# Two attention loops: the value product a unit later in a bank of its own, scores in a ring of three banks, ahead of the projection

## Chip, cores and metric

The kernel runs on one core of a Trainium2 chip. The metric is the time on the device in microseconds (us), the median of several runs.

## What is computed

A trunk of two layers over 256 prompt tokens and 512 sample tokens, model width 1024, all in float32. Each layer is an attention and then a routed mixture of experts, with residual adds. The two attentions are all that the change touches:

```python
def _mla(h, ...):        # attention A, layer 0: 16 heads, q and k of 96, v of 64
    proj = h @ w_in      # c_q (384), c_kv (256), k_r (32)
    q = _rms(c_q) @ w_uq; kv = _rms(c_kv) @ w_ukv   # rotary on 32 of q, and on k_r
    ...
def _gqa_axial(h, ...):  # attention B, layer 1: 16 query heads, 8 kv heads of 128
    proj = h @ w_qkv     # q and k get an RMS norm and a rotary per head
    ...
def one_block(qi):       # both: prompt attends to prompt, sample to sample
    sc = einsum(qi, k) * scale
    p = softmax(sc)
    return einsum(p, v)
```

## The kernel before

The program runs its blocks one after the other with a barrier between them: attention A (`mla_block`), output projection and router (`output_block`), experts (`moe_block`), then attention B (`gqa_block`), output and experts again, and a last norm. Every engine has its own in-order instruction stream, and all order between engines is by semaphores written out by hand.

**Groups and units.** Each attention loop has eight groups of two heads (in B with the one kv head that they share). A group is six units, here u0 to u5: `UNITS = [(0,0),(0,1),(2,0),(4,0),(2,1),(4,1)]`, first query tile and head. A unit is 256 queries (two tiles j = 0, 1 of 128) of one head; u0 and u1 are prompt units with 256 keys, the others sample units with 512. Units are numbered on as n. Most operands are split in a high part (fp32r) and the rest, a low part, so a product takes three matmuls.

**A unit's path.** `pe_scores` (TensorE, queries by keys), `dve_max` (VectorE: row maxima and their negatives), `act_exp` (ScalarE: exponentials with row sums), `dve_rinv` (VectorE: reciprocals), `pool_scale` (GpSimd: probabilities times reciprocals), `pe_turn` (TensorE: transposes into PSUM bank T[j]), `act_high` and `dve_low` (high and low parts out of T), `pe_pv` or `pe_pv_stacked` (TensorE: value product oT), and the output copy: in B `act_out` (ScalarE), in A `low_values` (ScalarE) and then `out` (VectorE), which adds the halves. SyncE stores the output to DRAM.

**Order in a step.** In the step of unit n TensorE issues turn(n), a piece of the next group's projection, the value product of n, and scores(n+2). ScalarE: high(n), exponentials (n+1), the piece's copies, the output copy (n), in A then the splits of the weights of two groups ahead. VectorE: low(n), reciprocals (n+1), the piece's work, in A `out`(n), maximum (n+2), splits. GpSimd: scaling (n+1), then staging in A or the tile's normalisation in B.

**The projection in between.** In A it has six pieces, p = 0 to 5: keys, queries and values of the next group; VectorE rotates the queries of four of them (lines 707 to 714). In B it is one token tile t = 0 to 5 at each unit: `project` (24 matmuls), `projected` (ScalarE copies it, squares it), `squared` (VectorE), `tile` (GpSimd: power, normalisation, table), `rotate` (VectorE), `turn` (TensorE: three transposes of the normalised tile, line 1259), `turned` (parts of the result). Each tile's `turn` comes one unit after its `project`; tile 5's in u0 of the group that it belongs to, behind that step's own `project`. Scores of u2 need all six tiles.

**PSUM.** Eight banks of 512 float32 a partition: four hold scores (two units by two tiles), two are T[0] and T[1], two hold the projection. The value product oT lies in half of T[1], so the turn of tile j = 1 waits for `out_done` of the unit before.

**SyncE in B** issues, group by group, the weight loads of two groups ahead and then the stores of a group; after the stores of group 6 it waits for the last projection and loads `w_o_b` (8 MB), then stores group 7.

## Time and profile before

| what | value |
|---|---|
| median of 3 runs | 2383.52 us (2380.80 to 2385.99) |
| the profiled execution's own time | 2383.84 us |
| its span, first to last instruction | 2382.1 us |
| mean granted TensorE clock | 0.955 |
| busy: TensorE, VectorE, ScalarE, GpSimd | 90%, 70%, 56%, 30% of the span |

PE is TensorE's matmuls, PEld its weight loads, DVE VectorE, ACT ScalarE, POOL GpSimd, SP SyncE. The engines overlap, so shares do not add up. The clock is a share of full speed. "[idle before <- X]" in a timeline means that the engine stood idle so long, and that X ended the wait. A matmul's length includes the time in which it drains, so lengths of matmuls in a row overlap.

### The profile page before, as it was taken

The numbers are of one execution on the slowest core, as the hardware profiler recorded it, in microseconds if no ns is written. First come the engines' busy times: TensorE is split into PE (matmuls) and PEld (weight loads), VectorE is DVE, ScalarE is ACT, GpSimd is POOL, SyncE is SP. The second block draws the span as 40 slices with busy tenths as digits, with TensorE's granted clock in tenths as the row PEclk, the third lists the DMA queues.
The fourth block names the chain that finished last, engine by engine and source line by source line (L and its number), as shares of the span: only waits on it lengthen the run. The fifth ranks groups of instructions, "written<-read, shape, count | busy, mean of one in ns | idle before, by whom it ended". The sixth has DMA issues, their size and how long they took to land. (4 is left out here: it accounts for less than half of the span.)

```text
span 2382.1 us, 31773 instructions
## 1 busy us (share of the span) xinstructions
PE 2147.7 (90%) x10404; PEld 1611.0 (68%) x10404; DVE 1666.1 (70%) x1944; ACT 1337.5 (56%) x1678; POOL 719.6 (30%) x622
## 2 busy tenths in 40 slices
PE   8898887969999999985899999959959999999993
PEld 5566665747777777764688888848847777777772
DVE  3577774578888888864566666543268888888883
ACT  3366653147777777753444445442117777777772
POOL 1243331012332333215445444420001333234222
PEclk9899998979999999997999999979979999999997
DMA  7000004859999999935111111053279999999973
GB/s 267 2 13 12 12 13 137 294 207 385 377 383 391 387 377 387 393 97 155 43 49 52 50 49 51 14 218 108 71 271 356 391 376 386 395 379 381 388 293 128
DMA packets 183868, 520.39 MB, mean 218 GB/s; under 512 B 13088, under 2 KB 66080, under 8 KB 183520
## 3 DMA queue, kind: packets, MB, share of 16 engines
q1 hardware_dynamic: 176608, 494.05, 55.3%
q0 software_dynamic: 7168, 25.17, 4.5%
q8 instruction: 51, 0.84, 0.2%
q14 instruction: 41, 0.34, 0.0%
HBM read 481.43 MB, written 37.75 MB: 218 GB/s over the span
## 5 line engine op out<-in xcount | busy, mean ns | idle before, releaser
L1887 DVE TENSOR_TENSOR m_w_lo<-s_raw,m_w_hi 128x2048 fp32r<-128x2048 f32 x384 | 865.8, 2288 | 144.8 <-ACT m_w_hi L1836 143.3
L1836 ACT ACTIVATE m_w_hi<-s_raw 128x2048 fp32r<-128x2048 f32 x384 | 731.4, 1917 | 175.6 <-PE m_ps_down L1932 77.1
L1807 POOL DMA_INDIRECT acc<-m_ye,m_row_scatter x32 | 47.0, 1470 | 688.3 <-ACT m_ye L1853 688.3
L1930 PE MATMUL m_ps_gate<-m_w_hi,m_xeT_hi 128*96 128x512 f32 x512 | 205.8, 402 | 3.8 <-DVE m_xeT_lo L1893 3.8
L1930 PE MATMUL m_ps_down<-m_w_hi,m_hidT_hi 128*96 128x512 f32 x512 | 203.7, 398 | 3.8 <-DVE m_hidT_lo L1893 3.8
L1932 PE MATMUL m_ps_gate<-m_w_hi,m_xeT_lo 128*96 128x512 f32 x512 | 204.0, 399 | 0.0
L1932 PE MATMUL m_ps_down<-m_w_hi,m_hidT_lo 128*96 128x512 f32 x512 | 204.0, 398 | 0.0
L1930 PE MATMUL m_ps_up<-m_w_hi,m_xeT_hi 128*96 128x512 f32 x512 | 203.8, 398 | 0.0
L1932 PE MATMUL m_ps_up<-m_w_hi,m_xeT_lo 128*96 128x512 f32 x512 | 202.5, 396 | 0.0
L1931 PE MATMUL m_ps_gate<-m_w_lo,m_xeT_hi 128*96 128x512 f32 x512 | 202.4, 395 | 0.0
L1931 PE MATMUL m_ps_down<-m_w_lo,m_hidT_hi 128*96 128x512 f32 x512 | 202.3, 395 | 0.0
L1931 PE MATMUL m_ps_up<-m_w_lo,m_xeT_hi 128*96 128x512 f32 x512 | 200.6, 392 | 0.0
L1803 POOL COPY m_row_scatter<-s_row_of 96x1 uint32 (+1 forms) x32 | 177.7, 5554 | 50.2 <-DMA acc<-m_ye,m_row_scatter 50.2
L1246 PE MATMUL b_ps_projected<-b_w_hi,b_xnT 128*128 128x512 f32 x384 | 158.6, 413 | 0.9 <-DVE b_w_lo L1142 0.9
L1248 PE MATMUL b_ps_projected<-b_w_hi,b_xnT_lo 128*128 128x512 f32 x384 | 154.2, 402 | 0.0
L1247 PE MATMUL b_ps_projected<-b_w_lo,b_xnT 128*128 128x512 f32 x384 | 154.0, 401 | 0.0
L316 POOL TENSOR_TENSOR a_probs<-a_probs,a_rinv 128x512 f32<-128x512 f32 (+1 forms) x96 | 84.2, 897 | 173.0 <-DVE a_rinv L337 173.0
L316 POOL TENSOR_TENSOR s_raw<-s_raw,b_rinv 128x512 f32<-128x512 f32 (+1 forms) x96 | 88.4, 942 | 151.3 <-DVE b_rinv L337 151.3
L1637 PE MATMUL o_ps_y<-o_w_lo,o_oT_hi 128*128 128x512 f32 x288 | 115.1, 400 | 0.0
L1081 ACT ACTIVATE s_raw<-b_ps_projected 128x384 f32<-128x384 f32 x48 | 23.6, 493 | 156.6 <-PE b_ps_projected L1248 156.6
L1930 PEld LDWEIGHTS m_ps_down<-m_w_hi,m_hidT_hi 128*96 128x96 f32 x512 | 83.3, 163 | 40.2 <-DVE m_hidT_lo L1893 4.2
L1930 PEld LDWEIGHTS m_ps_gate<-m_w_hi,m_xeT_hi 128*96 128x96 f32 x512 | 83.4, 163 | 38.2 <-DVE m_xeT_lo L1893 4.4
(239 smaller groups left out, 4490.3 us busy)
## 6 DMA issues: line engine op xcount, KB each, us to landing
s_raw<-in_w_gate SPq DMA_DIRECT2D x128, 1024.0 KB, 7.8
s_raw<-in_w_up SPq DMA_DIRECT2D x128, 1024.0 KB, 7.5
s_raw<-in_w_down SPq DMA_DIRECT2D x128, 1024.0 KB, 8.1
s_raw<-in_w_qkv_b SPq DMA_DIRECT2D x16, 512.0 KB, 5.1
s_raw<-in_w_qkv_b SPq DMA_DIRECT2D x32, 256.0 KB, 5.8
s_raw<-in_w_o_b SPq DMA_DIRECT2D x1, 8192.0 KB, 23.0
acc<-o_x SPq DMA_DIRECT2D x12, 512.0 KB, 2.9
xn<-o_xn SPq DMA_DIRECT2D x12, 512.0 KB, 3.0
```

The source lines that it names most:

```text
L316: pool.tensor_tensor(part, part, self.rinv[:, unit % 2, j:j + 1].to_broadcast([P, nk * P]), ALU.mult).then_inc(self.scaled, 1)
L1246: pe.matmul(out, xnT[:, k, at], w_hi[:, slot, k, :], start=(k == 0), stop=False)
L1247: pe.matmul(out, xnT[:, k, at], w_lo[:, slot, k, :], start=False, stop=False)
L1248: last = pe.matmul(out, xnT_lo[:, k, at], w_hi[:, slot, k, :], start=False, stop=(k == KD - 1))
L1637: pe.matmul(y_ps[:, n, :], high, w_lo[:, k, cols], start=False, stop=False)
L1803: pool.tensor_copy(row_scatter[:, :], shared.row_of[:, bass.ds(e, 1)]).then_inc(scatter_rows_ready, 1)
L1807: pool.indirect_dma_start(out=io.acc, out_offset=bass.IndirectOffsetOnAxis(ap=row_scatter[:, :], axis=0), in_=ye[:, :], in_offset=None, co ...
L1836: act.activation(hi[:, split, :, :].rearrange("p k n -> p (k n)"), raw[:, slot, :], ACT.Copy).then_inc(hi_ready, 1)
L1887: dve.tensor_tensor(lo[:, split, :, :].rearrange("p k n -> p (k n)"), raw[:, slot, :], hi[:, split, :, :].rearrange("p k n -> p (k n)"), A ...
L1930: pe.matmul(out[:, cols], left_hi[:, k, :], hi[:, split, kk, cols], start=(k == 0), stop=False)
L1931: pe.matmul(out[:, cols], left_hi[:, k, :], lo[:, split, kk, cols], start=False, stop=False)
L1932: last = pe.matmul(out[:, cols], left_lo[:, k, :], hi[:, split, kk, cols], start=False, stop=(k == KD - 1))
```

## The change

It does four things in both loops. The value product gets a PSUM bank of its own (`oT_bank`), and the value product of unit n is issued in the step of unit n+1, behind turn(n+1); its output copies move along. The scores have three banks in place of four, used in turn, (2 * unit + j) % 3, so the scores of tile j wait for the exponentials three tiles back. Where the two tiles of a unit lie in banks 2 and 0 (u1 and u4), the maximum is two instructions. The scores are issued ahead of the projection piece, the exponentials and maxima one place earlier, and in B the turn of tile 5 moves to the head of u0's step. Cut to its core (`+` and `-` as usual; the same moves on ScalarE and VectorE that follow from these are shown for both loops):

```diff
-        self.S = s.psum("scores", [P, 2, 2, SAMPLE])
+        self.S = s.psum("scores", [P, 3, SAMPLE])
+        self.oT_bank = s.psum("oT", [P, SAMPLE])
-        self.oT = self.T[:, 1, 0:2, :]
+        self.oT = self.oT_bank[:, 0:2 * P].rearrange("p (j n) -> p j n", j=2)
+    def score_bank(self, unit, j):
+        return (2 * unit + j) % 3
 def pe_scores / pe_scores_of_parts:
-        wait(pe, self.exp_done, 2 * n - 2)
         for j in range(2):
+            wait(pe, self.exp_done, 2 * n + j - 2)
 def pe_turn:
-            if j == 1:
-                wait(pe, self.out_done, n)
 def pe_pv / pe_pv_stacked:
         pe.wait_ge(self.low_done, 2 * n + 2)
+        wait(pe, self.out_done, n)
 def dve_max:
+        if unit % 3 == 1:
+            for j in range(2):
+                last = dve.tensor_reduce(self.rowmax[:, unit % 2, j:j + 1], self.S[:, self.score_bank(unit, j), 0:nk * P],
+                                         AX.X, ALU.max)
+        else:
+            first = self.score_bank(unit, 0)
+            last = dve.tensor_reduce(self.rowmax[:, unit % 2, :], self.S[:, first:first + 2, 0:nk * P], AX.X, ALU.max)
 mla_block, scalar, before the loop and in a step:
             core.act_exp(act, 0, 0)
+            core.act_exp(act, 1, 1)
                     core.act_high(act, n, unit)
-                    if not (last and unit == NU - 1):
-                        core.act_exp(act, n + 1, (unit + 1) % NU)
-                    if not last:
-                        piece(g + 1, 1 - slot, unit)
-                    low_values(g, n, unit)
+                    if not (first and unit == 0):
+                        low_values(n - 1, (unit - 1) % NU)
+                    if unit == 0 and not first:
+                        piece(g, slot, NU - 1)
+                    if unit and not last:
+                        piece(g + 1, 1 - slot, unit - 1)
+                    if not (last and unit >= NU - 2):
+                        core.act_exp(act, n + 2, (unit + 2) % NU)
                     split_by_unit(split, g, unit)
 mla_block, vector, in a step:
-                    core.dve_low(dve, n, unit)
                     if not (last and unit == NU - 1):
                         core.dve_rinv(dve, n + 1, (unit + 1) % NU)
-                    if not last:
-                        piece(g + 1, 1 - slot, unit)
-                    out(g, n, unit)
+                    core.dve_low(dve, n, unit)
                     if not (last and unit >= NU - 2):
                         core.dve_max(dve, n + 2, (unit + 2) % NU)
+                    if unit:
+                        out(g, unit - 1)
+                    elif not first:
+                        out(g - 1, NU - 1)
+                        piece(g, slot, NU - 1)
+                    if unit and not last:
+                        piece(g + 1, 1 - slot, unit - 1)
                     split_by_unit(split, g, unit)
 mla_block, tensor, piece(g, p), then in a step:
-                wait(pe, piece_dve, g * 4 + [-1, 0, 1, 2, 2, 3][p])
+                wait(pe, piece_dve, g * 4 + [0, 0, 1, 2, 2, 3][p])
                     core.pe_turn(pe, n, unit, shared.ident[:, :])
-                    if not last:
-                        piece(g + 1, unit)
-                    ... value product of unit
+                    if unit:
+                        value_product(g, slot, unit - 1)
+                    elif not first:
+                        value_product(g - 1, 1 - slot, NU - 1)
                     ... scores of unit + 2
+                    if not last:
+                        piece(g + 1, unit)
 gqa_block, scalar, in a step:
+                    if unit == 0:
+                        turned(g, slot, TILES - 1, core.proj)
                     core.act_high(act, n, unit)
+                    if unit:
+                        core.act_out(act, g, n - 1, unit - 1)
+                    elif not first:
+                        core.act_out(act, g - 1, n - 1, NU - 1)
+                    if not (last and unit >= NU - 2):
+                        core.act_exp(act, n + 2, (unit + 2) % NU)
                     ... projected, turned, split_high as before
-                    core.act_out(act, g, n, unit)
 gqa_block, vector, in a step:
-                    core.dve_low(dve, n, unit)
                     if unit == 0:
                         rotate(g * NU + TILES - 1, TILES - 1)
                     ... dve_rinv(n + 1); turned(g, slot, TILES - 1) in u0
+                    core.dve_low(dve, n, unit)
+                    if not (last and unit >= NU - 2):
+                        core.dve_max(dve, n + 2, (unit + 2) % NU)
+                    if unit and not last:
+                        rotate(g * NU + NU + unit - 1, unit - 1)
                     ... squared, low_values, turned; the maximum no longer behind them
 gqa_block, tensor, before the loop and in a step:
                 if i == TILES + 1:
                     scores(0, 0, 0)
-                    scores(0, 0, 1)
                 if i >= 3:
                     turn(0, i - 3, first_turns)
+            scores(0, 0, 1)
-                    core.pe_turn(pe, n, unit, shared.ident[:, :])
-                    if not last:
-                        project(g + 1, 1 - slot, unit)
                     if unit == 0:
                         turn(g, TILES - 1, core.proj)
-                    elif not last:
-                        turn(g + 1, unit - 1, core.proj)
-                    core.pe_pv(pe, n, unit, ...)
+                    core.pe_turn(pe, n, unit, shared.ident[:, :])
+                    if unit:
+                        value_product(n - 1, slot, unit - 1)
+                    elif not first:
+                        value_product(n - 1, 1 - slot, NU - 1)
                     ... scores of unit + 2
+                    if not last:
+                        project(g + 1, 1 - slot, unit)
+                        if unit:
+                            turn(g + 1, unit - 1, core.proj)
 both, behind the loops: the value product and the output copy of the last unit
```

Besides, the blocks' first parts take other PSUM tiles for their work (`core.S[:, 0:2, :]` for the input norm, `core.S[:, 2, :]` and `core.oT_bank` for `c_ps`).

## Rows read from the trace of the kernel before

**Rows 1.** Busy by stretch: PE, PEld, DVE, ACT, POOL, clock, DMA, GB/s.
```profile
135.00:345.00 210.00, 188.03 (x1088) 143.05 (x1088) 162.70 (x362) 131.66 (x337) 79.28 (x115) 1.00 0.06 12
345.00:377.00 32.00, 21.34 (x99) 14.28 (x97) 16.86 (x40) 14.64 (x39) 9.33 (x10) 0.89 0.06 13
1160.00:1547.00 387.00, 377.35 (x2057) 318.38 (x2057) 244.64 (x548) 184.72 (x463) 184.24 (x207) 1.00 0.14 44
1547.00:1593.00 46.00, 27.95 (x150) 23.59 (x148) 17.68 (x40) 16.90 (x44) 12.02 (x13) 0.81 0.51 200
```

**Rows 2.** Waits of TensorE in attention A: us, times, longest.
```profile
PE a_ps_probsT L250 <- DVE a_out L758: 14.0, 18, 1.1
PE a_ps_probsT L271 <- DVE a_probsT_lo L345: 6.8, 15, 0.7
```

**Rows 3.** Waits of TensorE in attention B: us, times, longest.
```profile
PE b_ps_scores L235 <- DVE b_qkT_lo L1183: 8.2, 7, 1.2
PE b_ps_projected L1259 <- DVE b_normed L1174: 1.4, 6, 0.2
```

**Rows 4.** Timeline of TensorE in A: start, length, instruction, idle before.
```profile
140.30 0.72 PE L250 MATMUL a_ps_probsT<-s_ident,a_probs 128*128 128x128 f32 x4
...
144.94 0.38 PE L250 MATMUL a_ps_probsT<-s_ident,a_probs 128*128 128x128 f32 x2
146.01 0.41 PE L250 MATMUL a_ps_probsT<-s_ident,a_probs 128*128 128x128 f32 x2 [0.68 <-DVE a_out L758]
...
345.35 0.72 PE L250 MATMUL a_ps_probsT<-s_ident,a_probs 128*128 128x128 f32 x4
```

**Rows 5.** Timeline of VectorE, then ScalarE, in attention A.
```profile
226.43 1.23 DVE L325 TENSOR_REDUCE a_rowmax<-a_ps_scores 128x2 f32<-128x1024 f32 x1 [0.74 <-PE a_ps_scores L222]
...
227.87 1.28 DVE L345 TENSOR_TENSOR a_probsT_lo<-a_ps_probsT,a_probsT_hi 128x512 fp32r<-128x512 f32 x2
...
229.81 0.69 DVE L707 TENSOR_TENSOR a_qr<-a_ps_projected,a_rope_T 32x512 f32<-32x512 f32 x1
...
341.17 0.69 DVE L325 TENSOR_REDUCE a_rowmax<-a_ps_scores 128x2 f32<-128x512 f32 x1
...
226.87 1.09 ACT L294 ACTIVATE a_probsT_hi<-a_ps_probsT 128x512 fp32r<-128x512 f32 x2 [1.72 <-PE a_ps_probsT L250]
228.13 0.69 ACT L284 ACTIVATE a_probs<-a_ps_scores,a_negmax 128x512 f32<-128x512 f32 x1 [0.17 <-DVE a_negmax L329]
```

**Rows 6.** Timeline of TensorE at the two loops' starts.
```profile
104.91 1.26 PE L250 MATMUL a_ps_probsT<-s_ident,a_probs 128*128 128x128 f32 x4 [3.34 <-POOL a_probs L316]
...
1157.58 0.69 PE L250 MATMUL b_ps_probsT<-s_ident,s_raw 128*128 128x128 f32 x2 [1.86 <-POOL s_raw L316]
```

**Rows 7.** Timeline around B's last boundary: TensorE, GpSimd, VectorE.
```profile
1547.14 0.49 PE L1259 MATMUL b_ps_projected<-s_ident,b_normed 128*128 128x128 f32 x3
...
1553.04 0.55 PE L1259 MATMUL b_ps_projected<-s_ident,b_normed 128*128 128x128 f32 x3 [2.85 <-DVE b_normed L1174]
...
1550.92 1.00 POOL L1042 TENSOR_TENSOR s_raw<-b_normed,b_tables 128x384 f32<-128x384 f32 x1
...
1543.21 0.61 DVE L1170 TENSOR_TENSOR s_raw<-b_normed,b_tables 128x192 f32<-128x192 f32 x2
...
1551.44 0.95 DVE L1170 TENSOR_TENSOR s_raw<-b_normed,b_tables 128x192 f32<-128x192 f32 x2
```

**Rows 8.** Slices of 1 us at the loops' starts; clock after POOL.
```profile
110.00:111.00 1.00, 1.00 (x4) 0.54 (x3) 0.35 (x1) 0.93 (x3) 0.00 (x0) 0.63 0.00 0
1152.00:1153.00 1.00, 0.00 (x0) 0.00 (x0) 0.97 (x3) 1.00 (x2) 0.86 (x1) 0.50 0.00 0
1162.00:1163.00 1.00, 1.00 (x6) 0.83 (x5) 0.00 (x0) 0.00 (x0) 0.00 (x0) 0.98 0.48 129
```

**Rows 9.** Timeline of SyncE's queue, then ScalarE, in B's last group.
```profile
1549.86 0.43 SPq L1008 DMA_DIRECT2D s_raw<-in_w_o_b  x1
...
1573.63 0.39 ACT L305 ACTIVATE s_raw<-b_ps_probsT 128x256 f32<-128x256 f32 x1 [8.46 <-DMA o_b<-s_raw]
```

More of the change, by code:

```diff
@@ L221, in pe_scores @@
         for j in range(2):
-            last = pe.matmul(self.S[:, unit % 2, j, 0:nk * P],
+            wait(pe, self.exp_done, 2 * n + j - 2)
+            last = pe.matmul(self.S[:, self.score_bank(unit, j), 0:nk * P],
                              qT[0:self.dk, q_index, (tile + j) * P:(tile + j + 1) * P],
@@ L227, in pe_scores_of_parts @@
     def pe_scores_of_parts(self, pe, n, unit, high, low, q_index, k_index):
-        wait(pe, self.exp_done, 2 * n - 2)
         key, nk = keys_of(unit)
@@ L233, in pe_scores_of_parts @@
         for j in range(2):
-            queries, out = slice((tile + j) * P, (tile + j + 1) * P), self.S[:, unit % 2, j, 0:nk * P]
+            wait(pe, self.exp_done, 2 * n + j - 2)
+            queries, out = slice((tile + j) * P, (tile + j + 1) * P), self.S[:, self.score_bank(unit, j), 0:nk * P]
             pe.matmul(out, high[0:self.dk, q_index, queries], high[0:self.dk, k_index, keys], start=True, stop=False)
@@ L267, in pe_pv_stacked @@
         pe.wait_ge(self.low_done, 2 * n + 2)
+        wait(pe, self.out_done, n)
         for k in range(nk):
@@ L283, in act_exp @@
         for j in range(2):
[L284 removed]
+            act.activation(self.probs[:, unit % 2, j, 0:nk * P], self.S[:, self.score_bank(unit, j), 0:nk * P], ACT.Exp,
                            bias=self.negmax[:, unit % 2, j:j + 1], scale=self.scale,
@@ L324, in dve_max @@
         wait(dve, self.negmax_done, n)
-        dve.tensor_reduce(self.rowmax[:, unit % 2, :], self.S[:, unit % 2, :, 0:nk * P], AX.X,
-                          ALU.max).then_inc(self.rowmax_done, 1)
+        if unit % 3 == 1:
[5 more added lines that the diff above has]
+            last = dve.tensor_reduce(self.rowmax[:, unit % 2, :], self.S[:, first:first + 2, 0:nk * P], AX.X, ALU.max)
+        last.then_inc(self.rowmax_done, 1)
         dve.wait_ge(self.rowmax_done, n + 1)
@@ L630, in _, with low_values @@
             core.act_exp(act, 0, 0)
-            def low_values(g, n, unit):
+            core.act_exp(act, 1, 1)
+            def low_values(n, unit):
                 act.wait_ge(core.pv_done, n + 1)
@@ L750, in _, with out @@
             core.dve_rinv(dve, 0, 0)
-            def out(g, n, unit):
+            def out(g, unit):
+                n = g * NU + unit
                 head = UNITS[unit][1]
@@ L856, in scores, with value_product @@
                 core.pe_scores(pe, g * NU + unit, unit, qT, kT, 2 * slot + head, 2 * slot + head)
+            def value_product(g, slot, unit):
+                _, head = UNITS[unit]
+                pe.wait_ge(v_split, g * 2 + (1 if unit < 2 else 2))
+                core.pe_pv_stacked(pe, g * NU + unit, unit,
+                                   lambda t: V[:, slot, t, head, :, :].rearrange("p s n -> p (s n)"),
+                                   lambda t: V[:, slot, t, head, 0, :])
             for i in range(TILES + 1):
@@ L1224, in step @@
                             turned(g + 1, 1 - slot, unit - 1, core.proj)
-                    if not (last and unit >= NU - 2):
-                        core.dve_max(dve, n + 2, (unit + 2) % NU)
                     if unit in (2, 4) and not (isinstance(g, int) and g >= GROUPS - 2):
@@ L1267, in scores, with value_product @@
                                         head, 2)
+            def value_product(n, slot, unit):
+                core.pe_pv(pe, n, unit, lambda t: V[:, slot, t, :], lambda t: V_lo[:, slot, t, :])
             for i in range(TILES + 2):
@@ L1283, in step @@
                     n = g * NU + unit
-                    core.pe_turn(pe, n, unit, shared.ident[:, :])
-                    if not last:
-                        project(g + 1, 1 - slot, unit)
                     if unit == 0:
                         turn(g, TILES - 1, core.proj)
-                    elif not last:
-                        turn(g + 1, unit - 1, core.proj)
-                    core.pe_pv(pe, n, unit, lambda t: V[:, slot, t, :], lambda t: V_lo[:, slot, t, :])
+                    core.pe_turn(pe, n, unit, shared.ident[:, :])
[3 more added lines that the diff above has]
+                        value_product(n - 1, 1 - slot, NU - 1)
                     if unit < NU - 2:
```

36 lines of the change are left out of this document (14 added, 22 removed).

## Prediction

> **What bounds the kernel now.** I read the busy time by stretch first [rows 1]: the change touches only the two attention loops. In attention A (135 to 345 us: six of its eight groups) TensorE is busy 188.03 of 210 us at a granted clock of 1.00, in attention B (1160 to 1547 us) 377.35 of 387. So A has idle time on the engine with most work, B almost none, and each loop has a tail (345 to 377, 1547 to 1593) in which TensorE idles a third of the time. Then the list of who waited for whom, TensorE's part. In A two waits make up all of it [rows 2]: the second half of the turn waits for VectorE's `out` (the value product stands in bank T[1]), 14.0 us in 18 waits, and the value product for the low parts, 6.8 us in 15. In B [rows 3] it is the scores of u2 behind the split of the last tile, 8.2 us in 7, and 1.4 us. Last the timelines, for the lengths.
>
> A group of A takes (345.35 - 140.30) / 6 = 34.17 us [rows 4]. The waits are (14.0 + 6.8) / 6 = 3.47 us of it; each costs some 0.2 us more than its row, because TensorE's pipeline drains: the two transposes that start at 144.94 end by 145.32, and the row at 146.01 owns up to 0.68 although nothing was issued from about 145.14, which is 0.87. With 5.5 waits to a group that makes 3.47 + 1.1 = 4.6 us to be had.
>
> **The change in attention A.** (1) The value product has a bank of its own and comes a unit later: both waits of [rows 2] lose their cause, 4.6 us a group. (2) What comes back. VectorE is busy 162.70 us of 210 [rows 1], 26.5 us a group; the reduce of u1 and u4 is now two instructions, which I price by the difference of the two reduce rows [rows 5] (1.23 us for 1024 columns, 0.69 for 512: about 0.15 us fixed), so 26.8. TensorE without its waits needs 34.17 - 4.6 = 29.6. VectorE so has 2.8 us to spare, and loses it to order: it may not take the maximum before the scores of the same step, and in u3 its key split now waits for ScalarE's, which stands behind the exponentials that the same maximum released (two of 0.69 and a copy, about 1.9 us, less 0.4 of `out`: 1.5 idle). Then come u4 and u5, each with a rotation (three instructions of about 0.7, the first at 229.81), `out`, maximum, low parts (1.28), reciprocals and a split, about 5.5 us of VectorE [rows 5] where TensorE's mean step is 29.6 / 6 = 4.9. So VectorE is about 1 us late at the group's end: `out` of u4 holds the product of u5, and `out` of u5 that of u0. I put 1.0 + 0.7 us on these two. Bounds: 0, if VectorE catches up, and 3.6, if it becomes the pace itself (26.8 us of work plus that idle and its waits for scores, about 33). I take 1.7, so 2.9 us a group; over the seven groups that have projection pieces -20 us.
>
> (3) The last group has no pieces: from 345.35 to the end of the loop, 31 us, with TensorE busy 21.34 of the 32 us of that stretch [rows 1]. Before, the round of a unit was exponential, reciprocal, GpSimd's scaling, turn, high part, exponential. After, the scaling is a unit ahead, and the round is maximum (1.36 from 226.43 to the next instruction), exponentials (1.4), high parts (1.09), the second low part (0.7), maximum, 4.6, with hand-overs about 4.85 [rows 5]. Now it is 31 / 6 = 5.2 on the mean of short and long units, so some 5.7 for the four long ones: 0.85 x 4, and something at the end, where the last scaling starts earlier: -5 us (between 0 and -12, TensorE's whole idle time there).
>
> (4) The prologue: the scores of u1 now wait for the first exponential, and VectorE takes its second maximum before the first reciprocal. TensorE resumed at 104.91 [rows 6]; I add one small score, maximum and negation: +2 us (0 to 4). Attention A: -23.
>
> **The change in attention B.** (5) Its value product and scores move the same way, but there was little wait to remove: (8.2 + 1.4) / 7 = 1.4 us a group [rows 3], with two drains 1.8. To have scores of u2 ahead of the projection, the transposes of tile 5 move to the head of unit 0, and so out from behind a projection of eight times 0.7 us. What they wait for is the chain from the projection of tile 5 [rows 7]: ScalarE's copy and square, VectorE's sum and mean, then GpSimd's power, normalisation and multiply by the table (1550.92 to 1551.92), VectorE's crossed products and sum, and the transposes at 1553.04. The projection was through at 1547.14, where the next transposes were issued: 5.9 us. Before, the next projection hid this; it stood open only in the last group, where there is none (TensorE idle 2.85 us before 1553.04). After, TensorE has the 0.25 us of tile 4's transposes in it and then nothing: everything behind (turn, value product, scores, projection) is queued on the same engine. So 5.65 us idle instead of 1.8.
>
> In that row the crossed products took 0.95 us where the same pair otherwise takes 0.61 (1543.21): they started at 1551.44 beside GpSimd's multiply, which ended at 1551.92. Without that collision the chain could be 5.4 us, the lower bound of this term; I take 5.9, the only one measured. The Trainium skill, page "SBUF — State Buffer", section "Who interferes with whom", says that a VectorE instruction with two SBUF inputs and a GpSimd instruction that reads SBUF block each other whole, whichever issues first; by that rule the new order, which sets the pair free just as GpSimd's multiply begins, keeps the 5.9, and without it the sum below would be 3 us smaller. The trace agrees, with 0.95 against 0.61.
>
> (6) The clock. After a long idle stretch the granted clock is 0.50, the level of 1.2 GHz [rows 8]: in B's prologue it is down at 1152 and back at 1162, 4.4 us after dense work had begun again at 1157.58 [rows 6]; in A's prologue TensorE resumed at 104.91, after 3.34 us idle, and the clock came back in the slice from 110, some 5.5 us later. I take 4.4, which is from the same loop: half of that is lost, 2.2 us. Bounds: 0, if the clock stays, and 2.75.
>
> A boundary then costs 5.65 + 2.2 - 1.8 = +6.0 us. There are six of them (into groups 1 to 6): +36 us; bounds 6 x (5.15 - 1.8) = +20 and 6 x 6.6 = +40.
>
> (7) The seventh boundary leads into the last group, which another thing sets. The 8 MB load of `w_o_b` went out at 1549.86, once the store of the last unit of group 6 was issued, and the stores behind it landed only then: ScalarE stood 8.46 us until 1573.63 [rows 9], and some 19 us of chain followed to the loop's end [rows 1]. After, that store comes behind tile 5's transposes, a turn and a value product, about 9.5 us after the projection instead of 2.5, and so does the load: ScalarE is free 7 us later. But by then the last unit's scores and the turn of the one before are done, and I count 10 us of chain (output copy, half-clock product, exponential, scaling, turn, low part, product), not 19. Together -2 us (+5 to -8).
>
> (8) The prologue of B: the scores of u1 wait for the first exponential (after the table load), the second maximum goes ahead of the reciprocal and of two weight splits, and tile 5's transposes come before the first turn, after those splits: +2 us (0 to 5). More banks, other names of PSUM tiles and the moved `low_values` cost nothing: the same instructions, on ScalarE, which is busy 131.66 of 210 us. The number of DMAs is the same. Attention B: +36.
>
> **Sum.** -20 - 5 + 2 + 36 - 2 + 2 = +13 us on the profiled execution's 2383.84 us (its span is 2382.1; the median shown is 2383.52, so no correction is needed): 2397 us.
>
> **Rivals.**
> *The clock stays up at B's boundaries.* For it: A's tail, with TensorE idle a third of the time, has a mean above 0.50 (its row in [rows 1] says 0.89). Against it: both stretches of over 3 us in [rows 6, 8] lost it. Then a boundary is +3.85, B is +23 and the whole +0: 2384 us.
> *Nothing waits in attention A any more* (the other side): VectorE keeps up, TensorE alone sets the pace. By the starts of one group's instructions TensorE's bare work could be as low as 29.0, so 5.1 us x 7 = -36, the last group -12, prologue +2: -46 against +36, 2374 us. It decides from where A gives back more than 36 us. For it: VectorE's 26.8 is below 29. Against it: the order of u3 to u5 above.
> *VectorE becomes A's pace:* 33 us a group, -7 in all, last group -3, prologue +2, B +36: +28, 2412 us. For it: rotations that run beside GpSimd's scaling, and 26.8 us of work leave little for waiting. In this case the change doesn't do in A what it says.
>
> **Chances.** My forecast 0.50 (its own range 2389 to 2405), the clock 0.17, nothing waits in A 0.12, VectorE's pace 0.16, others between these 0.05. A measurement of this kernel can tell about 0.2%, 4.8 us, from no change. Faster takes the third case: 0.12. The same takes the clock case and the forecast's lower edge: 0.20. Slower the rest: 0.68. Leaving out half of each outer case, the range is 2377 to 2412.
>
> **What would show it.** In A: no wait of the turn for `out`, groups of about 31.3 us, TensorE's remaining waits at the value product for `out`, at u5 and u0. In B: a wait of line 1259's transposes for the normalised tile (`b_normed`) at each of seven boundaries, 5.6 us each, and the clock at 0.50 for some 4 us behind it; groups of 61.9 instead of 55.9 us. I am wrong if A's groups come near 29.5 or stay above 33, or if B's boundaries cost under 4 us.

## The result, and the profile after

The changed kernel takes 2401.24 us (2400.45 to 2403.61) where the kernel before takes 2384.76 us (2380.8 to 2386.0): a ratio of 1.0073, 95% interval 1.0059 to 1.0088. Forecast were 2397 us and slower; the range was 2377 to 2412. The profiled execution's own time is 2401.01 us, its span 2399.1 us, 17.0 longer than before.

Busy time by stretch of the changed kernel, columns as in [rows 1]; the stretches are A's steady groups, A's last group, B's steady groups, and B's end:

```profile
135.00:324.00 189.00, 179.57 (x1075) 142.93 (x1075) 159.91 (x372) 129.88 (x331) 73.76 (x112) 1.00 0.06 13
324.00:355.00 31.00, 21.35 (x104) 14.30 (x101) 19.41 (x44) 15.51 (x40) 9.34 (x10) 0.91 0.07 16
1140.00:1562.00 422.00, 389.35 (x2062) 329.33 (x2061) 266.74 (x560) 183.02 (x466) 209.99 (x205) 0.96 0.13 38
1562.00:1611.00 49.00, 26.72 (x143) 22.49 (x141) 17.39 (x39) 14.86 (x40) 12.18 (x13) 0.74 0.49 188
```

A has become shorter (steady groups end at 324 in place of 345) and is denser, 0.95 in place of 0.90 of TensorE. B has become longer, TensorE is busy 0.92 of it in place of 0.98, and its mean clock is 0.96 in place of 1.00. TensorE's waits say where (total us, times, longest), first in the whole span:

```profile
PE b_ps_projected L1290 <- DVE b_normed L1205: 37.7, 17, 5.3
...
PE a_ps_oT L276 <- DVE a_out L775: 15.9, 18, 2.5
...
PE b_ps_oT L263 <- ACT s_raw L310: 10.6, 1, 10.6
```

Line 1290 is 1259 of before, the transposes of a tile of B, line 276 A's value product. In A's six steady groups neither wait of [rows 2] is there any more; 8.8 us in 12 are left, at the value product for the output copy. In B all but 0.3 of the 8.2 us of [rows 3] have gone, and 37.7 us of waiting for a normalised tile have come, 35.6 of them at the seven boundaries between groups. The third row stands in B's last group. How much each part of the loops moved is read from timelines (start, length). TensorE in A:

```profile
106.49 1.26 PE L253 MATMUL a_ps_probsT<-s_ident,a_probs 128*128 128x128 f32 x4 [1.81 <-POOL a_probs L321]
...
136.64 0.60 PE L253 MATMUL a_ps_probsT<-s_ident,a_probs 128*128 128x128 f32 x4
138.14 0.35 PE L276 MATMUL a_ps_oT<-a_probsT_hi,a_V 128*128 128x256 f32 x1 [0.90 <-DVE a_out L775]
...
143.59 0.35 PE L276 MATMUL a_ps_oT<-a_probsT_hi,a_V 128*128 128x256 f32 x1 [0.35 <-DVE a_out L775]
...
323.74 0.60 PE L253 MATMUL a_ps_probsT<-s_ident,a_probs 128*128 128x128 f32 x4
```

The loop starts at 106.49 (104.91 in [rows 6]: +1.6); the turn of u0 of the second group stands at 136.64 and of the last at 323.74 (140.30 and 345.35 in [rows 4]). A group is (323.74 - 136.64) / 6 = 31.18 us, where it was 34.17. From the loop's start to the last group that is 217.25 us in place of 240.44: -23.2. What the last group makes of it is seen at the first matmul of the output projection of either layer. Its instructions in the kernel before (shortest/median/longest ns, first and last start):

```profile
L1636 PE MATMUL o_ps_y<-o_w_hi_own,o_oT_hi x192: 389/397/793, 387.4 to 1753.3; 128*128 128x512 f32 x192
...
L1636 PE MATMUL o_ps_y<-o_w_hi,o_oT_hi x96: 390/393/792, 1603.5 to 1739.4; 128*128 128x512 f32 x96
```

and in the changed one:

```profile
L1675 PE MATMUL o_ps_y<-o_w_hi_own,o_oT_hi x192: 389/397/794, 365.1 to 1771.2; 128*128 128x512 f32 x192
...
L1675 PE MATMUL o_ps_y<-o_w_hi,o_oT_hi x96: 390/392/793, 1622.2 to 1757.3; 128*128 128x512 f32 x96
```

Behind A the changed kernel is 387.4 - 365.1 = 22.3 us ahead, behind B 1622.2 - 1603.5 = 18.7 us late. B is followed at the transposes of tile 4, the last work before a boundary. Before the first boundary the kernel before has them at

```profile
1212.61 0.55 PE L1259 MATMUL b_ps_projected<-s_ident,b_normed 128*128 128x128 f32 x3 [0.24 <-DVE b_normed L1174]
```

and before the last at 1547.14 [rows 7]: 55.76 us a group. The changed kernel:

```profile
1192.07 0.55 PE L1290 MATMUL b_ps_projected<-s_ident,b_normed 128*128 128x128 f32 x3
...
1562.03 0.49 PE L1290 MATMUL b_ps_projected<-s_ident,b_normed 128*128 128x128 f32 x3
1567.83 0.90 PE L1290 MATMUL b_ps_projected<-s_ident,b_normed 128*128 128x128 f32 x3 [5.31 <-DVE b_normed L1205]
```

(1562.03 - 1192.07) / 6 = 61.66 us a group, +5.9. So the account, in us: A's start +1.6, its seven groups with projection -23.2, its last -0.7 (sum -22.3); from there to B's first boundary +1.8 (-20.5 at 1192.07); six boundaries +35.4 (+14.9 at 1562.03); B's last group +3.8 (+18.7); the rest -1.7. Sum +17.0.

One boundary, all engines, and below it the slices of 1 us there (the clock is the third column from the right):

```profile
1254.32 0.55 PE L1290 MATMUL b_ps_projected<-s_ident,b_normed 128*128 128x128 f32 x3
...
1257.81 0.99 POOL L1072 TENSOR_TENSOR s_raw<-b_normed,b_tables 128x384 f32<-128x384 f32 x1
1257.86 1.43 DVE L1201 TENSOR_TENSOR s_raw<-b_normed,b_tables 128x192 f32<-128x192 f32 x2 [1.31 <-POOL b_normed L1067]
1259.32 0.56 DVE L1205 TENSOR_TENSOR b_normed<-s_raw 128x384 f32<-128x384 f32 x1
...
1259.93 0.90 PE L1290 MATMUL b_ps_projected<-s_ident,b_normed 128*128 128x128 f32 x3 [5.07 <-DVE b_normed L1205]
```

```profile
1256.00:1257.00 1.00, 0.00 (x0) 0.00 (x0) 0.55 (x2) 0.00 (x0) 0.92 (x2) 1.00 0.00 0
1258.00:1259.00 1.00, 0.00 (x0) 0.00 (x0) 1.00 (x2) 0.00 (x0) 0.80 (x1) 0.50 0.00 0
1263.00:1264.00 1.00, 1.00 (x6) 1.00 (x6) 0.00 (x0) 0.00 (x0) 0.00 (x0) 0.50 0.00 0
1265.00:1266.00 1.00, 1.00 (x6) 0.80 (x5) 0.70 (x3) 0.30 (x2) 0.00 (x0) 1.00 0.06 16
```

TensorE stands 5.07 us between the transposes of tile 4 and those of tile 5, and works behind them at the clock's lower level, 0.50, for about 4.3 more; over the seven boundaries that stretch is 3.1 to 5.3 us. In the last group SyncE's queue and ScalarE:

```profile
1573.28 0.43 SPq L1038 DMA_DIRECT2D s_raw<-in_w_o_b  x1
...
1597.45 0.38 ACT L310 ACTIVATE s_raw<-b_ps_oT 128x256 f32<-128x256 f32 x1 [11.67 <-DMA o_b<-s_raw]
...
1610.83 0.38 ACT L310 ACTIVATE s_raw<-b_ps_oT 128x256 f32<-128x256 f32 x1 [3.06 <-PE b_ps_oT L265]
```

The load goes out 11.2 us behind the last transposes of tile 4 (2.7 before), and ScalarE stands 11.67 us for a store behind it (8.46 before, [rows 9]). The two stores that follow the load in SyncE's queue land 20.3 and 14.5 us after their issue, where 1.7 is usual.

### The profile page after: what moved, and what is told of

Same layout as the page of the kernel before. It is cut to its first block and busy times, and to the rows that moved or that the text cites. A ratio compares the mean times of both kernels' runs of the same rounds, so it can differ in the third digit from the quotient of the medians.

```text
span 2399.1 us, 31913 instructions
## 1 busy us (share of the span) xinstructions
PE 2149.1 (90%) x10404; PEld 1620.4 (68%) x10404; DVE 1687.2 (70%) x1976; ACT 1334.1 (56%) x1678; POOL 739.7 (31%) x622
## 5 line engine op out<-in xcount | busy, mean ns | idle before, releaser
L289 ACT ACTIVATE s_raw<-b_ps_scores,b_negmax 128x512 f32<-128x512 f32 (+1 forms) x96 | 58.4, 613 | 123.9 <-DVE b_negmax L340 123.8
L1970 PEld LDWEIGHTS m_ps_down<-m_w_lo,m_hidT_hi 128*96 128x96 f32 x512 | 83.4, 163 | 36.7
## 6 DMA issues: line engine op xcount, KB each, us to landing
s_raw<-in_w_o_b SPq DMA_DIRECT2D x1, 8192.0 KB, 23.7
```

The costliest lines, as they stand in the source:

```text
L289: act.activation(self.probs[:, unit % 2, j, 0:nk * P], self.S[:, self.score_bank(unit, j), 0:nk * P], ACT.Exp, bias=self.negmax[:, unit % ...
L1970: pe.matmul(out[:, cols], left_hi[:, k, :], lo[:, split, kk, cols], start=False, stop=False)
```

## Experiments

"Before's order" is the order in which the kernel before issues; the banks are the new ones in all of them.

**The two halves apart.** `a_only` leaves attention B in before's order. In tensor's step of B, and in the same way on the other engines:

```diff
 gqa_block, tensor, in a step (beside the changed kernel):
-                    if unit == 0:
-                        turn(g, TILES - 1, core.proj)
                     core.pe_turn(pe, n, unit, shared.ident[:, :])
-                    ... value_product(n - 1), scores(unit + 2)
                     ... project(g + 1, unit)
+                    if unit == 0:
+                        turn(g, TILES - 1, core.proj)
                     ... turn(g + 1, unit - 1)
+                    ... core.pe_pv(n), scores(unit + 2)
```

> Attention A as in the changed kernel; attention B issues everything in the order of the kernel before, but with the new banks (three for scores, one for the value product). Theory (A's gain and B's loss are separate, and B's loss is TensorE's stall at the transposes of tile 5, 5.07 us idle and 2.1 us of low clock per boundary): A's loop keeps its -22 us, B's groups go back to 55.9 us, nothing else moves: 2384.8 - 22 + 1 for B's prologue = 2364 us (2360 to 2368). Rival (the ring of three banks costs B its time, because scores of a unit must wait for exponentials of the unit before): B's groups stay above 59 us, the whole is over 2380.

Measured: 2361.32 us, 0.9908 (0.9892 to 0.9925) of the kernel before. B's groups are back at 55.78 us (tile 4's transposes from 1192.76 to 1527.45, six groups). The ring of three banks costs B's steady groups nothing.

`b_only` is the other half: attention A in before's order, B as changed. `core_only` has both in before's order, so that of the change only the banks are left, with the later scores of u1 in B's prologue that three banks ask for.

> Attention B as in the changed kernel; attention A in the order of the kernel before, with the new banks. Theory: B's groups 61.7 us as in the changed kernel, so +39 us in B beside the kernel that has the new banks alone; the whole is 2424 us less what the banks alone give A, which I put at 17 us: 2407 (2402 to 2425). Rival (B's loss hangs on where A's end leaves the clock or the transfers): B's groups differ from 61.7 by more than 1 us.

> Both attentions in the order of the kernel before; only the banks are new: the value product has its own, the scores have three. It tells which part of the change earns A's gain. Theory (the bank earns most of it: the second half of the turn no longer waits for the output copy, 14.0 us in six groups and some 0.2 us of drain for each of 18 waits; the value product's wait for the low parts, 6.8 us, stays): A's group 34.17 - 2.9 + 0.4 = 31.7 us, -17 us over seven groups, B as before: 2368 us (2364 to 2374). Rival (the product must come a unit later, or the wait only moves to the low parts): A's group over 33, 2378 us or more.

Measured: `b_only` 2428.78 us, 1.0183 (1.0162 to 1.0204); B's groups 61.63 us, as expected; the whole is above the expected 2402 to 2425, which counted a gain of 17 us from the banks. `core_only` 2386.15 us, 1.0007 (0.9997 to 1.0017): the banks alone earn nothing, and the expectation of 2368 fell with its theory. TensorE's waits in `core_only`, six groups of A:

```profile
PE a_ps_oT L276 <- issue: 22.4, 24, 1.8
```

The turn no longer waits for the output copy, but the product behind it now waits for the low parts: the row names no releaser, but each of the 24 products starts 0.10 us behind their end. These are 22.4 us where [rows 2] had 14.0 + 6.8; A's group is 34.45 us. Against `core_only` the order in B costs 42.6 us and the order in A gives back 24.8. The changed kernel, which has both, costs 15.1 more than `core_only`, where the two add up to 17.8: the halves are separate to within 3 us.

**Which part of A's order earns it.** `a_pv_late` keeps the product a unit late, but puts the scores behind the piece again; `a_scores_ahead` keeps the scores ahead, but puts the product back into its own unit. Both with B in before's order:

```diff
 mla_block, tensor, in a step, a_pv_late (beside a_only):
                     core.pe_turn(pe, n, unit, shared.ident[:, :])
                     value_product(g, slot, unit - 1)
-                    scores(g, slot, unit + 2)
                     piece(g + 1, unit)
+                    scores(g, slot, unit + 2)
 the same, a_scores_ahead (beside a_only):
                     core.pe_turn(pe, n, unit, shared.ident[:, :])
-                    value_product(g, slot, unit - 1)
                     scores(g, slot, unit + 2)
                     piece(g + 1, unit)
+                    value_product(g, slot, unit)
```

ScalarE's exponentials stand one unit ahead in the first, as before, and two in the second; the output copies go with the product, VectorE's maximum with the scores. In both, ScalarE's and VectorE's work on a piece is back in the piece's own unit, where `a_only` has it a unit behind TensorE's.

> Beside a_only: in attention A the value product stays a unit late in its own bank, but the scores go behind the projection pieces again, as in the kernel before; exponentials, maxima and rotations in the order before, output copy of the unit before. It tells whether the late product alone earns A's gain. Theory (it does: the product's wait for the low parts and the turn's wait for the output copy both go with it; the scores' place matters little): 2361 us, A's group 31.2 (2357 to 2367). Rival (the scores' place ahead of the pieces is needed, because VectorE's maximum and so its low parts come late): A's group over 32.5, 2370 us or more.

> Beside a_only, the counterpart to a_pv_late: in attention A the scores and the exponentials go ahead of the projection pieces as in the change, but the value product stands in its own unit, behind the piece, and its output copy with it. Theory (A's gain is that of the exponentials, which are now two units ahead of the turn, so that VectorE's low parts stand ahead of its maximum; a product behind the piece then finds its low parts ready): about as fast as a_only, 2361 us (2354 to 2368). Rival (both are needed, a product in its own unit waits for the low parts as it did before): 2372 us or more.

Measured: 2397.38 us, 1.0061 (1.0045 to 1.0078), and 2401.93 us, 1.0074 (1.0057 to 1.0091). Both theories fell: each of the two is slower than `core_only`, and `a_only` is 24.8 us faster than that. A's groups are 35.03 and 37.09 us, where `core_only` makes 34.45 and `a_only` 31.18. TensorE's waits in six groups, `a_pv_late`:

```profile
PE a_ps_probsT L253 <- POOL a_probs L321: 16.1, 48, 0.7
```

and `a_scores_ahead`:

```profile
PE a_ps_oT L276 <- DVE a_probsT_lo L356: 22.1, 12, 2.2
PE a_ps_oT L276 <- issue: 13.6, 18, 1.1
```

With scores late, the turn waits for the scaled probabilities. ScalarE's high parts wait there for the late product of the unit before (48.5 us in 31 waits in the same stretch), and the exponentials, the reciprocals and the scaling for the next turn stand behind them. With the product in its own unit it waits for the low parts; the rows that name no releaser are the same wait, each 0.10 us behind the end of the low parts. There VectorE comes to them late: ahead of them in its queue stand the piece's work and the output copy, and both wait for ScalarE, whose copies stand behind its exponentials. In the same stretch VectorE stood 40.0 us for ScalarE's copies of a piece and 20.0 for its half of the output copy. One such case in `a_scores_ahead`:

```profile
227.64 0.42 DVE L719 TENSOR_TENSOR a_qr<-a_ps_projected,a_rope_T 32x256 f32<-32x256 f32 x1 [3.21 <-ACT a_qT L597]
...
229.09 0.42 DVE L771 TENSOR_TENSOR a_out<-a_ps_oT,a_out 64x256 f32<-64x256 f32 x1
...
229.56 0.73 DVE L356 TENSOR_TENSOR a_probsT_lo<-a_ps_probsT,a_probsT_hi 128x256 fp32r<-128x256 f32 x2
...
230.39 0.35 PE L276 MATMUL a_ps_oT<-a_probsT_hi,a_V 128*128 128x256 f32 x1 [1.90 <-DVE a_probsT_lo L356]
```

So either order closes a round over several engines within one unit. That A's order as a whole earns the 24.8 us is shown, and that neither of these parts of it does. Which of its moves have to stand together is not: beside the product and the scores, `a_only` has the pieces' work a unit later, two thirds of VectorE's waits in `a_scores_ahead` are at that work, and no run moves it by itself.

**What is left in A.** `out_first` moves VectorE's output copy ahead of the maximum:

```diff
 mla_block, vector, in a step (beside a_only):
                     core.dve_low(dve, n, unit)
+                    out(n - 1)
                     core.dve_max(dve, n + 2, (unit + 2) % NU)
-                    out(n - 1)
```

> Beside a_only: in attention A VectorE makes the output copy of the unit before ahead of the maximum, not behind it. Theory (what is left of TensorE's waits in A, 16.0 us in 18, is VectorE coming late to the output copy): the waits at the value product shrink to under 5 us, A's group 31.2 - 1.2 = 30.0 us and the last group 2 us shorter: 2352 us (2348 to 2358). Rival (VectorE's work sets the pace, whatever its order, or the maximum is then late in the copy's place): waits move, 2359 to 2365 us.

Measured: 2360.35 us, 0.9903 (0.9887 to 0.9920), A's group 31.19 us: nothing gained, as the rival has it. The wait for the output copy is gone from the steady groups, and others have its place:

```profile
PE a_ps_scores L227 <- ACT a_probs L289: 3.1, 6, 0.6
PE a_ps_probsT L253 <- POOL a_probs L321: 1.4, 4, 0.3
```

**B's boundary.** `u0_mended` is the changed kernel with the projection of u0 alone put ahead of tile 5's transposes and the scores of u2:

```diff
 gqa_block, tensor, in u0 (beside the changed kernel; ScalarE and VectorE alike):
-                    turn(g, TILES - 1, core.proj)
                     core.pe_turn(pe, n, 0, shared.ident[:, :])
                     ... value_product(n - 1)
+                    project(g + 1, 1 - slot, 0)
+                    turn(g, TILES - 1, core.proj)
                     scores(g, slot, 2)
-                    project(g + 1, 1 - slot, 0)
```

> The changed kernel, but in the first unit of each group of B the projection goes ahead of the transposes of tile 5 and of the scores of u2, so that the chain of tile 5 is hidden again; all other units keep the new order. Theory: the stall and the low clock at the boundaries go (-7.2 us each), but the scores of u3, which need a bank that the exponentials of u2 set free, now come only a turn and a value product (2 us) behind the scores of u2, while maximum and exponentials take 3.2: 1.2 us of waiting a group, and the 1.2 us before the scores of u2 are back: B's group 56 to 57 us, the whole 2371 us (2364 to 2378). Rival (the new order of the other units costs B its time): groups over 59 us, over 2385.

Measured: 2377.9 us, 0.9972 (0.9959 to 0.9984), just inside the theory's range; the group is 58.70 us (tile 4's transposes from 1192.73 to 1544.91), above its 57 and below the rival's 59. TensorE's waits from B's first boundary on:

```profile
PE b_ps_scores L240 <- DVE b_qkT_lo L1215: 14.3, 7, 2.2
PE b_ps_projected L1294 <- DVE b_normed L1206: 5.4, 10, 3.5
PE b_ps_scores L240 <- ACT s_raw L289: 2.3, 4, 0.8
```

The stall of 5 us is gone, and with it 23 us of the whole. What took its place are the two waits that were named: 2.1 to 2.2 us at each boundary for the low parts of tile 5, larger than expected, and up to 0.8 for the bank, smaller. And at three of the six boundaries the clock fell (windows of B's first boundary, where it did, and of the second, where it did not):

```profile
1200.00:1210.00 10.00, 7.92 (x33) 6.09 (x32) 3.83 (x11) 3.69 (x11) 4.03 (x5) 0.83 0.51 147
1259.00:1270.00 11.00, 7.93 (x41) 6.12 (x40) 5.20 (x13) 3.69 (x11) 4.73 (x5) 1.00 0.52 160
```

These don't make up all of the 2.9 us by which a group is longer than in `a_only`; the rest was not traced.

**The clock's share.** `filler` keeps TensorE at work in the stall:

```diff
 gqa_block, tensor, in u0 (beside the changed kernel):
+                        if not first:
+                            pe.wait_ge(core.low_done, 2 * n)
+                            for i in range(38):
+                                pe.matmul(core.T[:, 0, 0:2, :], xnT[:, i % KD, 0:P], xnT[:, i % KD, 0:2 * P],
+                                          start=True, stop=True)
                         turn(g, TILES - 1, core.proj)
```

> The changed kernel, with 38 added matmuls of 256 columns (results never used) in front of the transposes of tile 5 in groups 1 to 7, so that TensorE works through most of the 5.07 us in which it stood; they need no data that is late, and 38 x 0.117 = 4.4 us of them end before the tile is ready. Theory (2.1 us of each boundary are the clock's: 4.2 us at 0.50 behind the stall): granted clock 1.00 over the boundaries, groups of 61.7 - 2.1 = 59.6 us, and over the six boundaries -12.6 us: 2388 us (2385 to 2392). Rival (the slow stretch behind the stall is not the clock's, or the added matmuls delay the tile's chain): 2400 us or more.

Measured: 2392.1 us, 1.0036 (1.0022 to 1.0051): 9.1 us less than the changed kernel, 0.1 us above the theory's range. The group is 59.97 us (tile 4's transposes from 1194.86 to 1554.66), 1.7 less. Slices of a boundary of `filler`:

```profile
1257.00:1258.00 1.00, 1.00 (x10) 1.00 (x10) 0.00 (x1) 0.00 (x0) 0.92 (x2) 1.00 0.00 0
...
1262.00:1263.00 1.00, 1.00 (x9) 0.95 (x9) 0.15 (x1) 0.08 (x1) 0.00 (x0) 1.00 0.00 0
```

The clock stays at 1.00. It is worth 1.7 us a boundary, the standing still the other 4.2 (59.97 - 55.76).

**The chain of tile 5.** `dve_multiply` takes away what runs beside VectorE's crossed products: VectorE makes GpSimd's product itself.

```diff
 gqa_block (beside the changed kernel):
 gpsimd, tile:
-                pool.tensor_tensor(straight[:, :, :], normed[:, t % 2, :, :], tables[:, t, 0, :, :], ALU.mult)
 vector, rotate, behind the two crossed products:
+                dve.tensor_tensor(straight[:, :, :], normed[:, t % 2, :, :], tables[:, t, 0, :, :], ALU.mult)
```

> The changed kernel, but in attention B VectorE also makes the product of the normalised tile with the first table, which GpSimd made beside VectorE's crossed products; GpSimd only normalises. Theory (the crossed pair of tile 5 takes 1.43 us at the boundary, where 0.63 is its length otherwise, because GpSimd's multiply runs beside it): the pair falls to 0.65 us, the added product takes about 0.6, so the chain and TensorE's stall of 5.07 us change by less than 0.4 us and the whole stays within 3 us of 2401. Rival (the pair is slow there for another reason, for instance ScalarE's or the DMAs' traffic): the pair stays above 1.2 us, the stall grows by the added product, 2405 us or more.

Measured: 2405.63 us, 1.0093 (1.0078 to 1.0108). VectorE and TensorE at a boundary of it:

```profile
1262.56 0.63 DVE L1197 TENSOR_TENSOR s_raw<-b_normed,b_tables 128x192 f32<-128x192 f32 x2 [1.31 <-POOL b_normed L1067]
1263.10 0.55 DVE L1199 TENSOR_TENSOR s_raw<-b_normed,b_tables 128x384 f32<-128x384 f32 x1
...
1264.37 0.90 PE L1288 MATMUL b_ps_projected<-s_ident,b_normed 128*128 128x128 f32 x3 [4.28 <-DVE b_normed L1203]
```

The pair falls from 1.43 to 0.63, as the theory says. The stall falls from 5.07 to 4.28, more than the 0.4 us of the theory, and the whole is 4.4 us longer, more than its 3. The group stays (tile 4's transposes from 1197.14 to 1566.41, 61.55 us): the transposes of tile 4 now wait 0.65 us there, where the changed kernel has 0.12, and those of tile 2 0.60 in place of 0.17. The 4 us more are not the boundaries': B's prologue, from its first projection to tile 5's transposes, takes 68.7 us (1072.05 to 1140.79) in place of 65.3 (1071.26 to 1136.53). VectorE's added products of six tiles lie in it; that they are the cause was not tried, and `after_load_act` below, which has none of them, takes 66.8 us for the same stretch.

**The load in B's last group.** ScalarE issues `w_o_b` on its own queue, with A changed and B in before's order (`load_act`), and in the changed kernel (`after_load_act`):

```diff
 gqa_block, sync:
-            sp.wait_ge(proj_done, NU * GROUPS)
-            sp.dma_start(shared.w_o_b, io.w_o_b[0].rearrange("(k p) n -> p k n", p=P))
 scalar, step, ahead of the units:
+                if last:
+                    act.wait_ge(proj_done, NU * GROUPS)
+                    act.dma_start(shared.w_o_b, io.w_o_b[0].rearrange("(k p) n -> p k n", p=P))
```

> Beside a_only: the 8 MB load of w_o_b is issued by ScalarE, on its own queue, at the head of B's last group; SyncE's queue holds the stores alone. Theory (the last group's stall, 8.46 us of ScalarE before and 11.67 us after the change, comes from stores queued behind the load on SyncE's queue): ScalarE no longer waits for a store there, TensorE's wait of 5.8 us goes, B's last group is 6 us shorter: 2355 us (2352 to 2358). Rival (the load fills the DMA engines, and the stores land late whichever queue they are on): 2360 to 2363 us.

> The changed kernel, with the 8 MB load of w_o_b issued by ScalarE on its own queue at the head of B's last group. It asks why the last group became 3.4 us longer where a gain of 2 was forecast. Theory (the later load holds the stores, ScalarE stands 11.67 us for one of them, and little of that is covered): the stall goes, the last group is 9 us shorter, 2392 us (2389 to 2395). Rival (the last group's length comes from its rounds of maximum, exponentials and low parts, and the stall only takes the place of other waits): 2398 us or more.

Measured: `load_act` 2356.64 us, 0.9887 (0.9870 to 0.9903), 4.7 us less than `a_only`; `after_load_act` 2393.6 us, 1.0039 (1.0024 to 1.0054), 7.6 less than the changed kernel. ScalarE no longer waits for a store in either. In `after_load_act` the last group takes 31.7 us from tile 5's transposes (1573.59) to the last output copy (1605.26), where the changed kernel takes 43.0 (1567.83 to 1610.83). Of these 11.3 us its profiled execution, the slowest of four at 2396.22 us, keeps 4.8, because it comes to that group 5.8 us later, by parts that the edit leaves as they were. The load also goes out earlier there, 0.5 us behind tile 4's last transposes and not 11.2; the two effects are not separated in it. In `load_act` the issue moves by 0.8 us only. In `load_act` the load takes 24.7 us, 23.7 in the changed kernel, and the stores beside it land in 5.9 us (median). The Trainium skill, page "DMA: Bandwidth & Descriptors", section "Queues, rings and completion order", says that each DMA engine takes turns between the queues it has work for, a packet at a time; these rows agree.

**A version that beats both.** `both_fixes`: A as changed, B in before's order, the load on ScalarE's queue, and tile 5's transposes inside the projection of u0 (ScalarE's copies of the two in the same order):

```diff
 gqa_block, tensor (beside load_act):
-            def project(g, slot, t):
+            def project(g, slot, t, within=None):
                 for k in range(KD):
                     ...
+                    if within and k == 4:
+                        within()
 in u0:
-                        project(g + 1, 1 - slot, 0)
-                        turn(g, TILES - 1, core.proj)
+                        project(g + 1, 1 - slot, 0, within=last_turn)    # turn(g, TILES - 1, core.proj)
```

> Beside a_only (attention A changed, B in the order before): w_o_b issued by ScalarE, and in the first unit of each group of B the transposes of tile 5 stand inside the projection, behind its fifth of eight steps, so that ScalarE's copy and VectorE's split of that tile are hidden behind the rest of it. Theory (the 8.2 us that the scores of u2 waited in seven groups, with a drain of 0.25 each, go): TensorE no longer waits before those scores, B's group 55.8 - 1.3 = 54.5 us, 2356.6 - 9 = 2348 us (2345 to 2352). Rival (the chain of tile 5 is not ready by then, or the projection's own copies come late in its place): a new wait inside the projection or before the next transposes, 2354 us or more.

Measured: 2347.1 us (2342.68 to 2348.71), 0.9850 (0.9836 to 0.9863) of the kernel before, and 54 us less than the changed one; the profiled execution is the fastest, 2342.68. B's group is 54.31 us (turns of u0 at 1191.19 and 1517.06, six groups); TensorE around the scores of u2:

```profile
1191.19 0.60 PE L253 MATMUL b_ps_probsT<-s_ident,s_raw 128*128 128x128 f32 x4
...
1195.11 0.49 PE L1293 MATMUL b_ps_projected<-s_ident,b_normed 128*128 128x128 f32 x3
...
1198.23 0.40 PE L240 MATMUL b_ps_scores<-b_qkT_hi 128*128 128x512 f32 x1
```

No wait stands at the transposes in the middle of the projection, and none at the scores.

## Why the prediction was right, and where it was not

**A's steady groups (1, 2): right in size, the credit wrongly shared.** Forecast 31.3 us a group and -20; measured 31.18, and -23.2 with the first group, which alone gave 5.2. The waits left over stand where they were put, at the products of u5 and u0, 0.90 and 0.35 us in the group shown and 1.5 in the mean of six (forecast 1.0 and 0.7). But the step gave the gain to the bank and the late product. `core_only`, `a_pv_late` and `a_scores_ahead` show that these don't earn it alone: the bank gave nothing, and the late product with the scores in their old place lost. And the step explained the 1.7 us that come back by VectorE's lateness at the output copy; `out_first` takes that wait away, and the group stays 31.19. What sets the last 1.7 us is open.

**A's last group (3): too large.** -0.7 in place of -5, inside the bounds. The rounds became as short as estimated, turns at 327.71, 332.00, 336.47, 341.64 and 346.54. But the last product now comes 5.95 us behind the last turn (3.72 before): a unit late, it stands behind the output copy of the unit before. That was not counted.

**A's prologue (4) and B's (8): right**, +1.6 and +1.8 for +2 each; the second holds what lies between the two loops too.

**B's boundaries (5, 6): right, with three small errors that cancel.** +5.9 us each for +6.0, seven waits of 4.9 to 5.3 us where 5.65 was forecast, and the clock at 0.50 for 3.1 to 5.3 us behind them. Both costs were put too high: the chain is 5.6 us from transposes to transposes, not 5.9, and the clock is worth 1.7 (`filler`), not 2.2. So was the gain: by the sum only about 1.1 of the 1.8 us came, and small waits of transposes that it counted as gone (1.4 us in six groups) are 2.1 us in the changed kernel. `a_only` and `b_only` show that the new order in B is all of B's loss, and `u0_mended` that hiding the chain again takes back half of a group's 5.9 us, 23 of 40 us in the whole.

The crossed products at the boundary took 1.43 us, longer than the 0.95 of [rows 7]; the lower bound, a chain without the collision, did not come, and `dve_multiply` shows that GpSimd's product beside them is the cause. That bound had taken 0.5 us off for the collision, where its own row gives 0.34. The Trainium skill, page "SBUF — State Buffer", section "Who interferes with whom", was cited for this; the rows agree, 1.43 against 0.63 us.

**B's last group (7): wrong in sign, inside its bounds.** +3.8 in place of -2. The mechanism was the named one, and the terms were mis-sized: the load went out 8.5 us later against tile 4's transposes, not 7, ScalarE stood until 1597.45, and 13.4 us of chain followed, not 10. `after_load_act` shows what the load in the stores' queue, and its late issue, cost: 11.3 us of that group.

**The rivals.** "Nothing waits in A" fell with 31.18 us a group (29 was its case), "VectorE becomes A's pace" too (33). "The clock stays up" fell at every boundary. The forecast case held. The sum came out 4 us too low, and that it came so near is partly luck: the two last groups were 10.1 us worse than forecast, and A's steady groups (3.2 us), what follows B (1.7) and small differences gave 6 of that back.

## What to carry to other kernels

When an operation moves to the head of a loop's step, ask which chain it waits for and what stood in front of it: here a projection of 24 matmuls had hidden a chain of 5.6 us over three engines, and the move cost 5.9 us a group where the waits it was to remove were 1.4. Edits that loosen a round over several engines may earn nothing one by one, so price them together, and test them together before discarding any. A large load whose results are needed much later does not belong in the queue that a tight loop's small stores go through: here that was worth 4.7 and 7.6 us.

## What was not expected of the hardware

The same wait of 2.1 to 2.2 us before the scores of u2 in `u0_mended` lowered the clock at three boundaries of six (means of 0.83, 0.86 and 0.86 over their windows) and left it at 1.00 at the others; waits of about 5 us lowered it every time.

GpSimd's product of 128x384 took 0.99 to 1.17 us in 30 cases of the changed kernel's B loop, and 2.94 to 2.96 in the 12 that began inside VectorE's split of the weights (VectorE and GpSimd):

```profile
1248.56 2.39 DVE L1173 TENSOR_TENSOR b_w_lo<-s_raw,b_w_hi 128x2048 fp32r<-128x2048 f32 x1 [0.94 <-ACT b_w_hi L1103]
1248.88 2.95 POOL L1072 TENSOR_TENSOR s_raw<-b_normed,b_tables 128x384 f32<-128x384 f32 x1
```

GpSimd's product ends 0.88 us behind VectorE's split, a little less than its own length: it stood until the other's instruction was through. At the boundary above VectorE began 0.05 us behind GpSimd and lost 0.8 us in the same way, so either engine can be the one that pays.
